# Hybrid pooling and HGRN2 block: first loads asked for ahead of the others, opening tile walked by halves

## The edit

A semaphore `rest_due` is raised when the fifth of the 17 warm-up products is done, and SyncE's queue waits for it between the first weights and everything else. So only the first weights (204 KB) and the first half of x's first tile (256 KB) are asked for at once. TensorE walks tile 0 by halves: all three products of the first half, then those of the second; its number of matmuls stays. VectorE makes the low part of the first weights ahead of the low part of the second half tile.

```diff
+WARM = 17
+WARM_FIRST = 5
...
-        x_half_loaded = sem("x_half_loaded")
+        x_half_loaded, rest_due = sem("x_half_loaded"), sem("rest_due")
...
             sp.dma_start(F_own[:, 0:FCOLS + KT + 2 * HEADS], w_first0).then_inc(first_loaded[0], 16)
+            sp.wait_ge(rest_due, 1)
             sp.dma_start(X[0][:, HALF:T], x_t[0][:, HALF:T]).then_inc(x_loaded[0], 16)
...
             low_x(0, 0)
+            first_low(0)
             low_x(0, 1)
-            first_low(0)
...
+            def opening_products():
+
+                pe.wait_ge(fhi_ready, 1)
+                for half in range(2):
+                    cols = slice(half * HALF, (half + 1) * HALF)
+                    for i, (w, h) in enumerate(((v_hi, h_hi), (v_hi, h_lo), (v_lo, h_hi))):
+                        if i < 2:
+                            pe.wait_ge(xlo_ready if i else xhi_ready, half + 1)
+                        elif half == 0:
+                            pe.wait_ge(flo_ready, 1)
+                        for head in range(FIRST):
+                            mm = pe.matmul(F_BANK[head][:, cols], w[:, head * P:(head + 1) * P], h[:, 0, cols],
+                                           start=(i == 0), stop=False, skip_group_check=True)
+                return mm
...
-                        if i < 2 and (half == 0 or k == 0):
-                            pe.wait_ge(xlo_ready if i else xhi_ready, prepared(k) if k else half + 1)
+                        if i < 2 and half == 0:
+                            pe.wait_ge(xlo_ready if i else xhi_ready, prepared(k))
                         for head in range(FIRST):
                             mm = pe.matmul(F_BANK[head][:, cols], w[:, k * FCOLS + head * P:k * FCOLS + (head + 1) * P], h[:, k, cols],
-                                           start=(k == 0 and i == 0), stop=(k == KT - 1 and i == 2), skip_group_check=True)
+                                           start=False, stop=(k == KT - 1 and i == 2), skip_group_check=True)
                 return mm
...
             pe.wait_ge(ones_ready, 1)
-            keep_warm(17)
-            for k in range(KT - 1):
+            keep_warm(WARM_FIRST).then_inc(rest_due, 1)
+            keep_warm(WARM - WARM_FIRST)
+            opening_products().then_inc(a_done, 1)
+            for k in range(1, KT - 1):
                 first_products(k, (0, 1, 2)).then_inc(a_done, 1)
```

More of the change, by code:

```diff
@@ L939, in keep_warm @@
                 for _ in range(count):
-                    pe.matmul(BZ[:, 0:P], ones, ones, start=True, stop=True)
+                    mm = pe.matmul(BZ[:, 0:P], ones, ones, start=True, stop=True)
+                return mm
             pe.wait_ge(ones_ready, 1)
-            keep_warm(17)
-            for k in range(KT - 1):
+            keep_warm(WARM_FIRST).then_inc(rest_due, 1)
+            keep_warm(WARM - WARM_FIRST)
+            opening_products().then_inc(a_done, 1)
+            for k in range(1, KT - 1):
                 first_products(k, (0, 1, 2)).then_inc(a_done, 1)
```

## The computation

```python
def hybrid_layer(x, norm_g, w_in, pool_w, pool_scale, lb, rec_norm_g, w_out):
    h = rmsnorm(x, norm_g)                       # x is (1, 1024, 1024)
    proj = jnp.einsum('btd,de->bte', h, w_in)    # w_in is (1024, 6144)
    # split into pool_in, pool_gate, q, f_logit, i_in, rec_gate, 1024 columns each
    y_pool = causal_multiscale_pool(pool_in, pool_w, pool_scale) * jax.nn.silu(pool_gate)
    f = lb + (1.0 - lb) * jax.nn.sigmoid(f_logit)
    rec = hgrn2_chunked(heads(jax.nn.silu(q)), heads(1.0 - f), heads(i_in), heads(jnp.log(f)))
    ...
    y = jnp.concatenate([y_pool, y_rec], axis=-1)
    return x + jnp.einsum('bte,ed->btd', y, w_out)
```

## Baseline

| what | value |
|---|---|
| median of 3 runs | 293.4 us |
| the profiled execution's own time | 292.73 us |
| its span on the slowest core (5) | 290.9 us |
| spans of the eight cores | 289.4 to 290.9 us |
| mean granted TensorE clock of the cores | 0.995 to 0.999 |
| TensorE busy, matmuls | 283.5 us, 97% |
| VectorE, ScalarE busy | 198.3 us (68%), 137.9 us (47%) |
| chain that ended last | TensorE 95%, DMA 2% |
| DMA of the opening, by issue line | w_raw<-w_first 7 x 192 KB, x tiles 7 x 512 KB, two halves of 256 KB, F_own 204 KB |

### Its profile

How to read it: one execution, slowest core, us unless ns; L and a number is a source line. 1 busy time by engine, 2 the same in 40 slices (tenths; PEclk the granted TensorE clock), 3 DMA queues, 4 the chain that set the end, 5 groups by cost and what they waited for, 6 DMA issues and landing times.

```text
span 290.9 us, 4107 instructions; the slowest of 8 cores (289.4 to 290.9 us)
## 1 busy us (share of the span) xinstructions
PE 283.5 (97%) x1650; PEld 239.9 (82%) x1650; DVE 198.3 (68%) x234; ACT 137.9 (47%) x169; POOL 1.5 (1%) x8
## 2 busy tenths in 40 slices
PE   8899999999999999999999999999999999999992
PEld 8788888888888889888898888888888888888881
DVE  0599869986997583476653685779766857523692
ACT  2998467222345346264365424243552733324672
POOL 0000000000000000000100000000000000000000
PEclk9999999999999999999999999999999999999998
DMA  6994364232006652554846424154066144992001
GB/s 146 306 332 166 145 177 133 72 144 75 0 14 208 214 139 100 196 143 145 221 148 211 144 74 136 51 157 164 2 217 219 65 154 134 347 298 88 2 0 72
DMA packets 13986, 41.90 MB, mean 144 GB/s; under 512 B 1552, under 2 KB 4368, under 8 KB 13968
## 3 DMA queue, kind: packets, MB, share of 16 engines
q1 hardware_dynamic: 13680, 41.12, 45.1%
q10 hardware_dynamic: 288, 0.52, 0.7%
HBM read 41.11 MB, written 0.52 MB: 143 GB/s over the span
## 4 chain that ended last, share of the span: by engine, by line
PE 95%; DMA 2%; ACT 0%; DVE 0%; issue 0%
PE BW L1000 30%; PE BZ L978 11%; PE BX L1069 8%; PE BZ L1022 8%; PE BY L1097 4%; PE BX L1035 4%; PE BX L933 4%; PE BX L978 4%; PE BW L933 4%; PE BW L978 4%; PE BY L933 4%; PE BX L1022 4%; DMA kT<-x_t 2%; PE BY L1087 2%; PE BX L1049 1%; PE BY L1118 1%
## 5 line engine op out<-in xcount | busy, mean ns | idle before, releaser
L607 DVE TENSOR_TENSOR w_lo<-w_raw,w_hi 128x1024 fp32r<-128x1024 f32 x51 | 61.7, 1223 | 46.9 <-ACT w_hi L404 46.0
L404 ACT ACTIVATE w_hi<-w_raw 128x1024 fp32r<-128x1024 f32 x51 | 53.6, 1057 | 38.4 <-DMA w_raw<-w_units 11.4
L1000 PE MATMUL BW<-v_hi,h_hi 128*128 128x512 f32 x128 | 51.7, 404 | 0.0
L1000 PE MATMUL BW<-v_lo,h_hi 128*128 128x512 f32 x128 | 49.9, 390 | 0.0
L1000 PE MATMUL BW<-v_hi,h_lo 128*128 128x512 f32 x128 | 49.9, 390 | 0.0
L457 ACT ACTIVATE v_pre<-BW,rin 128x512 f32<-128x512 f32 x14 | 9.6, 686 | 41.7 <-PE BW L1000 41.7
L1000 PEld LDWEIGHTS BW<-v_lo,h_hi 128*128 128x128 f32 x128 | 24.0, 188 | 5.2
L1000 PEld LDWEIGHTS BW<-v_hi,h_hi 128*128 128x128 f32 x128 | 24.1, 188 | 4.5
L1000 PEld LDWEIGHTS BW<-v_hi,h_lo 128*128 128x128 f32 x128 | 24.1, 188 | 4.3
L438 ACT ACTIVATE FS<-FS 128x1024 f32<-128x1024 f32 x8 | 8.5, 1062 | 19.7 <-DVE FS L658 19.5
L668 DVE TENSOR_TENSOR_SCAN FS<-FS,zero 128x896 f32<-128x896 f32 x8 | 16.2, 2020 | 0.3
(11 more groups left out here) (205 smaller groups left out, 525.8 us busy)
## 6 DMA issues: line engine op xcount, KB each, us to landing
w_raw<-w_units SPq DMA_DIRECT2D x59, 512.0 KB, 4.6
rinB<-gains SPq DMA_DIRECT2D x3, 512.0 KB, 5.1
kT<-w_units SPq DMA_DIRECT2D x3, 512.0 KB, 7.2
w_raw<-w_first SPq DMA_DIRECT2D x7, 192.0 KB, 10.5
kT<-x_t SPq DMA_DIRECT2D x2, 512.0 KB, 8.4
v_own<-x_t SPq DMA_DIRECT2D x1, 512.0 KB, 10.9
S<-x_t SPq DMA_DIRECT2D x1, 512.0 KB, 10.5
Q<-x_t SPq DMA_DIRECT2D x1, 512.0 KB, 10.8
```

Of the source, the lines that this page charges most:

```text
L404: act.activation(like_raw(split_target(unit, w_hi, v_hi), n), raw(n), ACT.Copy).then_inc(hi_ready, 1)
L607: dve.tensor_tensor(like_raw(split_target(unit, w_lo, v_lo), n), raw(n), like_raw(split_target(unit, w_hi, v_hi), n).bitcast(f32), ALU.sub ...
L1000: mm = pe.matmul(BW[:, t % 2 * HALF:(t % 2 + 1) * HALF], x[:, k, tile], w[:, cols], start=(k == 0 and i == 0), stop=(k == KT - 1 and i == ...
```

## Expected

The prediction took TensorE, waiting for the first loads and then the chain nearly to the end, to bound the kernel. A gain of 0.9 less 0.2 made it 0.7 us faster: 292.7 us, range 292.2 to 293.5.

## Measured

Change in run time: +0.22%.

The changed kernel takes 293.96 us (median of 21 runs, 293.56 to 295.96) against 293.40 us before (median of 21, 292.99 to 293.88): ratio 1.0022, interval 1.0014 to 1.0030. It is 0.2% slower, 0.6 us. The two profiled executions took 292.73 us (before) and 293.83 us (after): they lie 1.1 us apart, the medians 0.6, so what is read from this pair overstates the loss.

What follows compares the result with a forecast made beforehand.

Steps and rivals of the forecast that it cites:

- The first step: At the kernel's start, the first weights and first half tile, loaded alone, land at 5.0 to 5.5 us.
- The gain: At TensorE's first real product: it goes on when the warm-up ends, near 7.4 us instead of 8.29, 0.9 us gained.
- The cost: At tile 1: other loads asked for about 2 us later, little of it reaching that tile, 0.1 to 0.2 us stall.
- The later load of the second half tile: In tile 0: walking by halves asks for the second half 2 us after the start, so its later load is hidden.
- The slack: At the opening's end: VectorE has 0.71 us to spare before the row sums; an advance of 0.8 should just pass.
- The strongest case for the other side: At tile 1: the whole 2.1 us delay arrives, cast weights at 14.0 instead of 11.9, giving 294.9 us; slower given 0.09.
- The rule that an earlier start carries through: From the first real product on, the chain is TensorE nearly to the end, so an earlier start should carry through.

## Review

### Why the prediction was wrong

The prediction was 292.7 us, 0.7 faster, with 57% on faster; its sum was a gain of 0.9 at the start less a stall of 0.2 at tile 1. Measured: 293.96 against 293.40, slower by 0.2%. Both terms failed: the gain was 0.3 to 0.5 us, and the late loads cost up to 1.6 us, in the main not at tile 1 but at the end of the opening.

**The main cause.** Everything but the first weights and the first half tile is now asked for at 3.58 us instead of 1.19, so the DMA queues run short at the start of a stream of 6.4 MB. The transfers lost there are not made up: in the mean of the cores the queues had moved 1.49 MB by 8 us before and 1.18 MB after, and by 24 us 6.41 and 5.79 MB. The first of the later weights, which land behind that stream, were cast 2.3 us later (27.50 instead of 25.21 in the mean). VectorE, which works in order, then began the split of head 4's weights 1.8 us later (37.87 instead of 36.08 us, slowest core against slowest core), the row sums of the norm had to wait for it (39.01 instead of 38.02), and TensorE waited for the norm (0.56 and 0.32 us in core 4). The kernel behind that point took 248.8 to 249.0 us in every core of both profiles, so a delay there is a delay of the end.

Undoing the late asking undoes the loss. From the first product to rinB, the last step of the norm, every core took 33.65 to 33.70 us before, and the mean was 34.44 after (34.39 in a second profile). With the wait for the fifth warm-up product taken out and the walk by halves kept, it was 33.66 to 33.72 us in the six cores compared, and the longest of them took 291.04 us against 291.13 of the kernel before. With tile 1's loads asked for at once too it was 33.67 to 33.71. With the wait alone and no walk by halves the longest core was 0.40 us longer than before; with the wait on the ninth product, 1.7 us later still, 1.92 us longer.

The start accounts for half of the missing bytes (in the second profile for two thirds, 0.28 of 0.43 MB): 0.31 MB by 8 us, 1.0 us at the 314 GB/s of the kernel before from 12 to 24 us. The other 0.31 MB went missing between 8 and 24 us, where the queues moved 288 GB/s instead of 307. In every kernel with the wait and only 0.46 MB ahead of it this rate was lower than before (288 to 299 GB/s), and in both kernels without the shortage it was not (306 and 307). Why the stream is slower later too is not shown.

**The first step: the two first loads alone land at 5.0 to 5.5 us.** Nearly right in one profile of the changed kernel, only partly in the other. In the slowest core of the first the first weights were cast at 6.30 us and the half tile at 6.74, though nothing else had been asked for before 3.58; before, core 5 had them at 6.72 and 7.42. In the second profile, taken in a later set of runs, seven of eight cores cast the half tile at 4.97 to 5.43 us, and the eighth at 6.41. So this was not what failed: the kernel was no faster than before in either set of runs. Cores go in pairs here: before, the first weights were cast at 5.04, 4.75, 5.03 and 5.07 us in cores 1, 2, 4 and 6 and at 6.78, 6.42, 6.72 and 6.99 in their neighbours 0, 3, 5 and 7. The Trainium skill, "HBM Reference", section "Specifications (TRN2)", says that the two cores of a pair share one memory's bandwidth, 716 GB/s, about 358 for each. The sustained 314 GB/s here lies under that share; between 3 and 6 us core 6 of the kernel before moved 368 GB/s, over it, beside its neighbour's 178.

**The gain: 0.9 us.** This term of the sum failed. The 0.95 us wait of core 5 was read as that of the kernel. Four of the eight cores (1, 2, 4, 6) had no such wait: their data lay ready before the warm-up ended. With the change the latest first product moved from 8.29 to 7.98 us (7.79 in the second profile) and the mean from 7.51 to 7.48 (7.20). So the slowest start gained 0.3 to 0.5 us, not 0.9, and even that was lost again behind it. A start brought forward on purpose gave nothing: with 14 warm-up products the first product came 0.5 us sooner than with 17 (6.70 against 7.20 us), rinB was copied at 41.66 instead of 41.59 us, and the kernel took 1.0010 of the time before, as against 1.0009 for the change beside it.

**The cost: little of the delay reaches tile 1, 0.1 to 0.2 us of stall, as the queues begin slowly in any case.** This term failed too, and it is what made the change a loss. For tile 1 it was nearly right. The other loads were asked for 2.4 us later (2 was expected). Tile 1's weights were cast at 11.36 us in core 4, as before in core 5 (11.40), in the mean of the cores at 11.18 instead of 10.23, and the wait at its first product was over 0.2 us in two cores only (0.63 and 0.36; in the second profile 0.69 and 0.80). But the sum stopped at tile 1 and put nothing for the stream behind it, where the delay cost 0.7 to 0.8 us in the mean of the cores and 1.6 us in the worst. The reason given was also wrong outside the core that was read: between 3 and 6 us the queues of cores 2, 4 and 6 moved 353 to 368 GB/s before, and the mean of the eight was 267, against 184 after.

**The later load of the second half tile, hidden by the walk by halves.** Right. In the changed kernel tile 0's second half is first used 2.2 us after the start (9.98 against 7.82 us in core 4), and no core of either profile waits for it; with the wait alone and no walk by halves three cores waited 0.62 to 1.56 us.

**The slack: 0.71 us to spare before the row sums, so that an advance of 0.8 should just pass.** The right place was looked at and the wrong thing put against it; 0.71 is also less than 0.8. The slack was held against an earlier TensorE, not against a later VectorE. Head 4's weights could be cast at 36.77 us instead of 34.99, 1.8 us later: that used up the slack and 1 us more, and the row sums began at 39.01 instead of 38.02.

**The strongest case for the other side** named the right cause, the late asking, and put its price at tile 1, 294.9 us. The price was paid behind the stream, and it was less. That tile 1 can be late too was seen when the wait stood on the ninth product: waits of 0.61 to 1.39 us there in all eight cores, and 294.86 us. That this is the predicted figure is chance: there the delay was 4.1 us and not 2.1.

**The rule that an earlier start carries through.** Right for the kernel before, where rinB follows the first product by 33.7 us in every core, and for all that comes behind the opening, the constant 248.9 us. It no longer holds in the changed kernel, where six of eight cores are held up by something later than the start.

Not settled: why the size differs between comparisons, 0.6 us in the first and 0.25 in the second set of runs. In the two profiles the way from the first product to rinB was as long (34.44 and 34.39 us), while the first product came at 7.48 us in the one and 7.20 in the other and 5.79 and 5.98 MB had been moved by 24 us; what makes either differ was not tried.

### What to carry to other kernels

Before taking loads away from beside a first load, see whether the queues are full later: if the stream behind it keeps them near their rate up to loads that someone waits for, as here, a byte not moved early comes late there. Keep enough asked for to bridge the pause; here 1.4 MB did, and 0.46 MB did not. Read a wait at the start on all cores, as the slowest core's wait may be half the cores' zero, and hold each slack of the profile against what the change delays as well as against what it advances.

### What was not expected of the hardware

Neighbouring cores (0 and 1, 2 and 3, and so on) got their first 204 KB 1.7 to 1.9 us apart in the kernel before, one near 5.0 and the other near 6.7 us, though both asked at 0.74; which of the two is early changes from profile to profile (core 2 before, core 3 with the wait taken out). The early one had moved 325 to 368 GB/s between 3 and 6 us, the late one 174 to 191. The duration of the same 17 warm-up products also varied from core to core of one run, from 5.58 to 6.46 us before and from 5.67 to 7.01 after, with a granted clock of 1.00 in every window of it that was read; in core 4 of the changed kernel the pace was still 7 matmul records in the microsecond from 6 to 7 us, in core 0 it was 12 already from 5 to 6. So the end of a warm-up counted in products lay up to 0.9 us apart on the cores of one run before and 1.3 after; what sets the pace is not shown.
